# Norm factors as exp(-0.5 ln) on ScalarE, and half of the first weight block as the first transfer

## The chip, the cores and the metric

The kernel runs on one core of a Trainium2 chip. The metric is the device time of one execution in microseconds (us). Every execution starts with all inputs in HBM and ends when all outputs are in HBM. A core has five engines that run their own instruction streams and meet only at semaphores: TensorE (PE, matmuls), VectorE (DVE), ScalarE (ACT), GpSimd (POOL) and SyncE (SP, which here issues nearly all DMAs).

## The reference

One layer of a hybrid decoder over 1032 tokens (1024 of a prompt, 8 sample tokens), width 1024, all in float32:

```
def rmsnorm(x, g):
    y = xf * lax.rsqrt(jnp.mean(xf * xf, axis=-1, keepdims=True) + EPS)
    return y * g

z = rmsnorm(x, g_mix) @ w_in                      # 1024 -> 2048
q, k, v, lru_x, lru_g, sc_b, sc_c, sc_u = split(z)
a_out = sliding window attention with sinks (8 query heads, 2 KV heads)
b_out = RG-LRU(conv4(lru_x)) * gelu(lru_g)
c_out = sc_b * conv3(sc_c * sc_u)
x = x + concat(rmsnorm(a_out), rmsnorm(b_out), rmsnorm(c_out)) @ w_out
up = rmsnorm(x, g_ffn) @ w_up                     # 1024 -> 5632
x = x + (silu(gt) * u) @ w_down                   # u, gt = conv3(up), 2816 -> 1024
y = rmsnorm(x, g_final)
```

There are six rmsnorms: of the input (x), of the three branches (A, B, C), before the feed-forward part (X) and the final one. Each needs one factor per token, 1/sqrt(mean + eps). The caches and states are outputs too.

## The kernel before

**Tiling.** Features lie on the 128 partitions, tokens on the free axis; the 1032 tokens are three tiles of 344. Each float32 matrix product is done as three passes of a short type: a weight block and an activation are each split into a high part (written by ACT, `hi`, L550) and a remainder (written by DVE, `w_lo_ffn`, L869), and PE sums high*high, high*remainder and remainder*high. A "job" is one output block of 128 features by one tile: 24 matmuls of 344 columns for a depth of 1024. Weight blocks of 512 KB come through three raw buffers (`load_slot`, L401) in a fixed order.

**Order.** Every engine's instruction list is written out by hand. PE does jobs of the input projection (slots 0 to 15), from slot 10 on woven in with 16 attention units, then 24 jobs of the output projection, then a loop over the feed-forward part, then the last down projection with the final norm.

**Start.** SP issues the first x tile in four parts of two feature blocks, with weight block 0 between part 0 and part 1 (L411 to L415), then weight block 1 (L416), then x tiles 1 and 2 (L418), then more weights. ACT makes the high part of x (times the gain, L572) for k = 0 and 1, then that of weight block 0 in two halves (L576, L577), then k = 2 to 7, then block 1 (`hi(1)`, L579). DVE makes the remainders: x for k = 0, 1 (L880), both halves of weight block 0 (L901, L903), x for k = 2 to 6, block 1 (L869), x for k = 7. PE's first job waits for the first half's remainder (`w0_lo_half`) and for each k of x (`h_ready`, L1572); its second job needs block 1.

**Norm factors.** The norm is applied after the matmul, in the evacuation (`evac`, L884, times `rstd`). Its steps: squares on ACT (L553, L581, L585), a tree of adds on DVE (`sq_tree`, L853), a matmul with a block of ones on PE (L1629, or L1798 at the end), a square root on ACT (`root`, L555, or `fin_root`, L817), and a reciprocal on DVE (`reciprocal`, L861, or `fin_reciprocal`, L1430). The factors are called x0 to x2, B0 to B2, A0 to A2, C0 to C2, X0 to X2 after norm and tile: 15 in all, and three of the final norm. The next ones-matmul into the same PSUM bank waits for the square root (`read_a`).

**End.** For each of the 24 last groups PE does six matmuls; DVE adds the result to x (`last_down_evac`, L1427) and adds up squares (`fin_add`, L1443); ACT squares (L809) and, for most blocks of tiles 0 and 1, applies the gain (L814). The square root of tile 0 stands behind square (1, 2) on ACT, and its reciprocal behind evacuation (1, 4) on DVE; those of tile 1 likewise in tile 2. PE may be at most four groups ahead of DVE's evacuations, and its sum over blocks 0 to 3 of a tile stands between two groups. POOL scales tile 0 and most of tile 1 (L521), DVE the rest (`fin_scale`, L1447), and SP writes y in twelve parts.

**Table loads.** ACT reads its functions from a table that holds one set of them. The compiler puts a load (ACT_TABLE_LOAD in the trace, at the line of the function that needs it) before an activation whose function is not in the set that is loaded. Line 564 and line 830 are one-column square roots that bring the load forward. The kernel also uses Exp and Ln for the decay constants (L591, L592), Sigmoid (L598), Tanh (L605), Exp (L606, L642), Sqrt (L610), Gelu (L614) and Silu (L759); Copy and Square need no load anywhere in the trace.

Of the kernel before, what the change touches and what calls it, by code (L numbers as in the profile page):

```python
# [29 lines left out]
P = 128  # L30
# [182 lines left out]
def build(nc, dram, outs):  # L213
    ctx = ExitStack()
    with ctx:
# [144 lines left out]
        w0_hi_half, w0_lo_half = sem("w0_hi_half"), sem("w0_lo_half")  # L360
        h_hi_ready, h_ready = sem("h_hi_ready"), sem("h_ready")
        job_done, job_read = sem("job_done"), sem("job_read")
        task_done, read_a, read_v = sem("task_done"), sem("read_a"), sem("read_v")
# [14 lines left out]
        fin_sq_ready, fin_added, fin_sum_done, fin_root_done = sem("fin_sq_ready"), sem("fin_added"), sem("fin_sum_done"), sem("fin_root_done")  # L378
# [19 lines left out]
        def _(sp):  # L398
# [12 lines left out]
            for p in range(4):  # L411
                k = slice(2 * p, 2 * p + 2)
                sp.dma_start(x_sb[:, k, tile(0)], dram["x"][:, k, tile(0)]).then_inc(x0_landed[p], 16)
                if p == 0:
                    load_slot(0, Z_BLOCK[0])  # L415
# [111 lines left out]
        def _(act):  # L527
# [27 lines left out]
            def root(name, dst, width):  # L555

                act.wait_ge(task_done, done_at(name))
                nc.scalar.activation(dst, (side_ps if name in SIDE else task_ps)[:, 0:TW], ACT.Sqrt, bias=eps[:, 0:1],
                                     scale=1.0 / width).then_inc(read_a, 1)

# [3 lines left out]
            nc.scalar.activation(small[:, 63:64], eps[:, 0:1], ACT.Sqrt)  # L564
            act.wait_ge(const_landed, 16)
            for t in range(NT):
                if t:
                    act.wait_ge(x_landed[t], 16)
                for k in range(KD):
                    if t == 0 and k % 2 == 0:  # L570
                        act.wait_ge(x0_landed[k // 2], 16)
                    nc.scalar.activation(h_hi[:, k, tile(t)], x_sb[:, k, tile(t)], ACT.Copy,  # L572
                                         scale=gain_mix[:, k:k + 1]).then_inc(h_hi_ready, 1)
                    if t == 0 and k == 1:
                        act.wait_ge(raw_landed[0], 16)
                        nc.scalar.activation(w_hi[0][:, 0:KD * P // 2], raw[0][:, 0:KD * P // 2], ACT.Copy).then_inc(w0_hi_half, 1)  # L576
# [6 lines left out]
            root(("norm", "x", 0), rstd[:, tile(0)], D)  # L583
# [3 lines left out]
            root(("norm", "x", 1), rstd[:, tile(1)], D)  # L587
            root(("norm", "x", 2), rstd[:, tile(2)], D)
# [46 lines left out]
            for t in range(NT):  # L635
                root(("norm", "B", t), rstd_b[:, tile(t)], 2 * P)
# [61 lines left out]
            for i in range(UNITS):  # L698
                if i >= 2:
                    probs_t_copy(i - 2)  # L700
                if i == 8:
                    square_a(0)
                if i == 10:
                    act.wait_ge(kv_stored, 16 * 2)
                    root(("norm", "A", 0), rstd_a[0], HG * P)
                if i == 13:
                    square_c(0)
                    merged_ab(0)
                if i == 14:
                    root(("norm", "C", 0), rstd_c[0], 2 * P)  # L710
# [15 lines left out]
            root(("norm", "A", 1), rstd_a[1], HG * P)  # L726
            probs_t_copy(UNITS - 1)
            hi(OUT_SLOT0 + 3)
            for o in range(NT * KD):
                if o:  # L730
                    hi(OUT_SLOT0 + o + 3)
                if o == 2:
                    square_c(1)
                    merged_ab(1)
                if o == 4:
                    square_c(2)
                if o == 3:
                    square_a(2)
                    root(("norm", "C", 1), rstd_c[1], 2 * P)
                if o == 5:  # L740
                    merged_c(1)
                    root(("norm", "A", 2), rstd_a[2], HG * P)
                if o == 8:
                    root(("norm", "C", 2), rstd_c[2], 2 * P)
                if o == 9:
                    merged_ab(2)
                if o == 11:
                    merged_c(2)
                if o in X2_AT:
                    x2_hi(*X2_AT[o])  # L750
                if o == 18:
                    root(("norm", "X", 0), rstd[:, tile(0)], D)
            root(("norm", "X", 1), rstd[:, tile(1)], D)
            x2_hi(2, 0, KD)
            root(("norm", "X", 2), rstd[:, tile(2)], D)
# [74 lines left out]
            nc.scalar.activation(small[:, 62:63], eps[:, 0:1], ACT.Sqrt)  # L830
# [7 lines left out]
            for t in range(NT):  # L838
                for m in range(KD):
                    fin_square(t, m)  # L840
                    if t and m == 2:
                        fin_root(t - 1)
                    if t < NT - 2 or t == NT - 2 and m < FIN_POOL:
                        fin_gain(t, m)
            fin_root(NT - 1)

        @block.vector
        def _(dve):
# [48 lines left out]
            x_split(0, range(2))  # L898
            h0_, h1_ = slice(0, KD * P // 2), slice(KD * P // 2, KD * P)
            dve.wait_ge(w0_hi_half, 1)  # L900
            V.tensor_tensor(w_lo[0][:, h0_], raw[0][:, h0_], f32(w_hi[0][:, h0_]), ALU.subtract).then_inc(w0_lo_half, 1)  # L901
            dve.wait_ge(w_hi_ready, 1)
# [7 lines left out]
            reciprocal(("norm", "x", 0), rstd[:, tile(0)])  # L910
# [7 lines left out]
            reciprocal(("norm", "x", 1), rstd[:, tile(1)])  # L918
            evac(2, k_sb)
            evac(3, x_pad[:, 3:])  # L920
            reciprocal(("norm", "x", 2), rstd[:, tile(2)])
# [168 lines left out]
            for j in range(len(FIRST_JOBS), FILL_JOB0):  # L1090
                s, t = z_job(j)
                if 28 <= j < 30:
                    reciprocal(("norm", "B", j - 28), rstd_b[:, tile(j - 28)])
# [119 lines left out]
            for i in range(UNITS):  # L1213
# [3 lines left out]
                if i == 0:  # L1217
                    reciprocal(("norm", "B", NT - 1), rstd_b[:, tile(NT - 1)])
# [8 lines left out]
                if i == 10:  # L1227
                    reciprocal(("norm", "A", 0), rstd_a[0])
                    a_scale(0)
# [8 lines left out]
                if i == 14:  # L1238
                    reciprocal(("norm", "C", 0), rstd_c[0])
                    dve.wait_ge(w_lo_ready, OUT_SLOT0)  # L1240
                    w_lo_ffn(OUT_SLOT0)
# [14 lines left out]
            for o in range(NT * KD):  # L1256
# [9 lines left out]
                if o == 0:  # L1266
                    reciprocal(("norm", "A", 1), rstd_a[1])
                    w_lo_ffn(OUT_SLOT0 + 3)
# [8 lines left out]
                if o == 4:  # L1277
                    reciprocal(("norm", "C", 1), rstd_c[1])
                    c_scale(1)
                if o == 6:  # L1280
                    c_lo(1)
                if o == 7:
                    reciprocal(("norm", "A", 2), rstd_a[2])
                if o == 8:
                    a_scale(2)
                if o == 9:
                    reciprocal(("norm", "C", 2), rstd_c[2])
# [8 lines left out]
                if o == 20:  # L1296
                    reciprocal(("norm", "X", 0), rstd[:, tile(0)])
# [55 lines left out]
            reciprocal(("norm", "X", 1), rstd[:, tile(1)])  # L1353
            carry_in(0, pad_g)
            carry_in(1, pad_u)
            for f in range(len(FIRST_JOBS)):
                s, t = FIRST_JOBS[f]
                if f == 4:
                    reciprocal(("norm", "X", 2), rstd[:, tile(2)])
# [69 lines left out]

            def fin_reciprocal(t):  # L1430
                dve.wait_ge(fin_root_done, t + 1)
                V.reciprocal(rstd[:, tile(t)], rstd[:, tile(t)]).then_inc(fin_rstd_ready, 1)  # L1432
# [79 lines left out]
            for t in range(NT):  # L1512
                for m in range(KD):
# [3 lines left out]
                    if t and m == 4:  # L1517
                        fin_reciprocal(t - 1)
# [3 lines left out]
            fin_reciprocal(NT - 1)  # L1522
# [6 lines left out]
        def _(pe):  # L1529
# [255 lines left out]
            def fin_sum(n):  # L1785
# [10 lines left out]
                if t and ms[0] == 0:  # L1796
                    pe.wait_ge(fin_root_done, t)
# [112 lines left out]
```

## Time and profile before

| | |
|---|---|
| time, median of 3 runs | 1124.78 us (1124.31 to 1125.24) |
| profiled execution, own time | 1124.28 us |
| span in it, first to last instruction | 1122.5 us |
| PE busy | 1099.5 us (98%) |
| PE weight loads busy | 1069.2 us (95%) |
| DVE busy | 795.8 us (71%) |
| ACT busy | 332.8 us (30%) |
| POOL busy | 18.8 us (2%) |
| mean granted TensorE clock | 0.996 |

The span is what the trace shows; the execution's own time is 1.8 us more. PE is nearly always busy, so time can only change where PE is not, in its first 13 us and in the last 15 us, or where a change makes PE wait. Matmuls overlap, so the start-to-start distance of two of them (0.156 us at the full clock for 344 columns) says more than the length of one.

### The profile page before, as it was taken

Reading aid. Unit: us, or ns where it says so; the run is one execution under the profiler, and the core shown is the slowest. Engines: PE = TensorE matmul, PEld = TensorE weight load, DVE = VectorE, ACT = ScalarE, POOL = GpSimd, SP = SyncE. Lnnn points to the kernel's source line nnn. Section 1 sums busy time; section 2 is a strip of 40 time slices with the busy share of each in tenths; the row PEclk is TensorE's granted clock in tenths of the full one; section 3 lists DMA queues with packets and bytes.
Section 4 is the critical chain, followed back from the end, with each engine's and each line's share of the span. In section 5 each row is a group of like instructions: output and inputs, shape, how many; then the busy total and the mean of one; then the engine's idle time right before and its main releaser. Section 6 shows DMA issues by size and latency. Waiting matters only on the chain.

```text
span 1122.5 us, 18120 instructions
## 1 busy us (share of the span) xinstructions
PE 1099.5 (98%) x6996; PEld 1069.2 (95%) x6996; DVE 795.8 (71%) x1524; ACT 332.8 (30%) x538; POOL 18.8 (2%) x30
## 2 busy tenths in 40 slices
PE   7999999999999999999999999999999999999995
PEld 6999988888999999999999999999999999999994
DVE  6963788998977866757666667565666667576778
ACT  7443445576456211111111111111111111111243
POOL 0000000000000000000000000000000000000004
PEclk9999999999999999999999999999999999999998
DMA  6311210125442111111111111111111111111104
GB/s 250 103 38 34 94 39 20 38 77 201 140 147 79 39 57 39 40 54 47 47 37 56 50 44 37 56 37 56 37 56 37 56 37 42 52 53 42 38 16 151
DMA packets 25178, 72.17 MB, mean 64 GB/s; under 512 B 3472, under 2 KB 10000, under 8 KB 25104
## 3 DMA queue, kind: packets, MB, share of 16 engines
q1 hardware_dynamic: 24992, 71.45, 18.5%
q8 instruction: 28, 0.46, 0.2%
q10 hardware_dynamic: 144, 0.15, 0.1%
q14 instruction: 14, 0.11, 0.0%
HBM read 66.76 MB, written 5.87 MB: 65 GB/s over the span
## 4 chain that ended last, share of the span: by engine, by line
PE 90%; DVE 6%; ACT 1%; issue 1%; DMA 1%; SPq 0%; DVEq 0%; ACTq 0%
PE psum L1538 70%; PE psum L1745 7%; PE psum L1575 2%; PE psum L1604 2%; PE psum L1606 2%; PE psum L1605 2%; PE psum L1691 1%; PE psum L1641 1%; PE psum L1681 1%; DMA x_sb<-in_x 1%; PE psum L1629 1%; PE psum L1591 1%; DVE zb L1432 0%; DVE att L1443 0%; DVE zb L975 0%
## 5 line engine op out<-in xcount | busy, mean ns | idle before, releaser
L1538 PE MATMUL psum<-h_hi,w_hi 128*128 128x344 f32 x1176 | 379.2, 322 | 0.5 <-DVE zb L1308 0.5
L1538 PE MATMUL psum<-h_lo,w_hi 128*128 128x344 f32 x1176 | 376.2, 320 | 0.0
L1538 PE MATMUL psum<-h_hi,w_lo 128*128 128x344 f32 x1176 | 376.1, 320 | 0.0
L550 ACT ACTIVATE w_hi<-raw 128x1024 fp32r<-128x1024 f32 x88 | 93.1, 1058 | 447.6 <-PE psum L1538 424.2
L1538 PEld LDWEIGHTS psum<-h_hi,w_hi 128*128 128x128 f32 x1176 | 221.2, 188 | 1.9 <-issue 0.8
L1538 PEld LDWEIGHTS psum<-h_lo,w_hi 128*128 128x128 f32 x1176 | 221.1, 188 | 0.9
L1538 PEld LDWEIGHTS psum<-h_hi,w_lo 128*128 128x128 f32 x1176 | 221.4, 188 | 0.0
L1349 DVE TENSOR_TENSOR x_sb<-psum,x_sb 128x344 f32<-128x344 f32 x240 | 121.6, 515 | 79.6 <-PE psum L1538 79.5
L1538 PE MATMUL psum<-act_hi,w_hi 128*128 128x344 f32 x480 | 153.9, 321 | 1.0 <-DVE x_sb L1349 1.0
L1538 PE MATMUL psum<-act_hi,w_lo 128*128 128x344 f32 x480 | 154.5, 322 | 0.0
L1538 PE MATMUL psum<-act_lo,w_hi 128*128 128x344 f32 x480 | 153.7, 320 | 0.0
L869 DVE TENSOR_TENSOR w_lo<-raw,w_hi 128x1024 fp32r<-128x1024 f32 x87 | 106.1, 1219 | 8.8 <-ACT w_hi L550 8.7
L1310 DVE TENSOR_TENSOR zb<-psum,zb 128x336 f32<-128x336 f32 x44 | 22.4, 508 | 114.2 <-PE psum L1538 111.3
L1538 PEld LDWEIGHTS psum<-act_hi,w_hi 128*128 128x128 f32 x480 | 90.3, 188 | 1.3 <-DVE x_sb L1349 1.3
L1538 PEld LDWEIGHTS psum<-act_lo,w_hi 128*128 128x128 f32 x480 | 90.4, 188 | 0.0
L1538 PEld LDWEIGHTS psum<-act_hi,w_lo 128*128 128x128 f32 x480 | 90.2, 188 | 0.0
L1308 DVE TENSOR_TENSOR zb<-psum,zb 128x344 f32<-128x344 f32 x88 | 44.7, 511 | 28.3 <-PE psum L1538 27.2
L975 DVE SCALAR_TENSOR_TENSOR zb<-zb,const 128x1048 f32<-128x1048 f32 x43 | 56.3, 1310 | 5.5 <-DVE zb L974 0.2
L977 DVE SCALAR_TENSOR_TENSOR zb<-zb,const 128x1024 f32<-128x1024 f32 x43 | 55.3, 1285 | 5.5 <-DVE zb L975 0.2
L766 ACT ACTIVATE act_hi<-zb 128x1032 fp32r<-128x1032 f32 x20 | 21.4, 1068 | 96.3 <-DVE zb L1338 92.2
L759 ACT ACTIVATE zb<-zb 128x1048 f32<-128x1048 f32 x22 | 23.8, 1081 | 79.1 <-DVE zb L979 79.1
L642 ACT ACTIVATE att<-att,small 128x256 f32<-128x256 f32 (+1 forms) x64 | 30.9, 484 | 42.3 <-DVE small L1033 42.3
(240 smaller groups left out, 1560.7 us busy)
## 6 DMA issues: line engine op xcount, KB each, us to landing
raw<-in_w SPq DMA_DIRECT2D x106, 512.0 KB, 3.2
x_sb<-in_x SPq DMA_DIRECT2D x8, 516.0 KB, 4.9
out_y<-x_sb SPq DMA_DIRECT2D x12, 344.0 KB, 2.5
x_sb<-in_x SPq DMA_DIRECT2D x2, 1376.0 KB, 11.4
x_sb<-in_x SPq DMA_DIRECT2D x4, 344.0 KB, 5.4
zb<-in_ck SPq DMA_DIRECT2D x1, 512.0 KB, 3.6
zb<-in_cv SPq DMA_DIRECT2D x1, 512.0 KB, 4.5
out_k_old<-in_k_keep SPq DMA_DIRECT2D x1, 508.0 KB, 5.8
```

Source lines behind the costliest of these rows:

```text
L550: nc.scalar.activation(split_hi[split_of(s)][:, :], raw[s % RAW][:, :], ACT.Copy).then_inc(w_hi_ready, 1)
L642: nc.scalar.activation(probs[b][:, c, low:], probs[b][:, c, low:], ACT.Exp, bias=neg_max[b][:, c:c + 1], accum_out=sums[b][:, c:c + 1])
L759: nc.scalar.activation(y_g, y_g, ACT.Silu).then_inc(silu_done, 1)
L869: V.tensor_tensor(split_lo[split_of(s)][:, :], raw[s % RAW][:, :], f32(split_hi[split_of(s)][:, :]), ALU.subtract).then_inc(w_lo_ready, 1)
L975: link(V.scalar_tensor_tensor(out=tmp, in0=pad[:, 1:1 + YC], scalar=w(1), in1=tmp, op0=ALU.mult, op1=ALU.add))
L977: V.scalar_tensor_tensor(out=out[:, 0:SEQ], in0=pad[:, 2:2 + SEQ], scalar=w(2), in1=tmp[:, 0:SEQ], op0=ALU.mult, op1=ALU.add)
L1308: V.tensor_tensor(pad[:, 2 + t * TW:2 + (t + 1) * TW], src, scale, ALU.mult).then_inc(job_read, 1)
L1349: V.tensor_tensor(x_sb[:, m, tile(t)], down_ps[d % 4], x_sb[:, m, tile(t)], ALU.add).then_inc(down_read, 1)
L1538: ins = mm(out, a, b, start=(at == 0), stop=(at == n - 1))
L1575: ins = mm(first_ps[f], a, b[:, k, tile(t)], start=(at == 0), stop=(at == 3 * KD - 1))
L1604: mm(out, wh, h_hi[:, k, tile(t)], start=(k == 0), stop=False)
L1745: ins = mm(out, a, b, start=(at == 0), stop=(at == 3 * KD - 1))
```

## The change

Two edits. First, each factor is now two activations on ACT: Ln of mean + eps, then Exp of -0.5 times that; DVE's reciprocal goes, and DVE only waits for the second activation (`rstd_ready`). The one-column activations that bring a table load forward become Ln. Second, weight block 0 is loaded as two halves of 256 KB, of which the first is SP's first transfer and the second goes between x parts 0 and 1; ACT makes its first half's high part before it touches x, and DVE its remainder before the remainders of x.

```
+            def factor(name, dst, width):
 
                 act.wait_ge(task_done, done_at(name))
-                nc.scalar.activation(dst, ..., ACT.Sqrt, bias=eps[:, 0:1],
+                nc.scalar.activation(dst, ..., ACT.Ln, bias=eps[:, 0:1],
                                      scale=1.0 / width).then_inc(read_a, 1)
+                act.wait_ge(read_a, read_at(name))
+                nc.scalar.activation(dst, dst, ACT.Exp, scale=-0.5).then_inc(rstd_ready, 1)
...
-            def reciprocal(name, dst):
-                dve.wait_ge(read_a, read_at(name))
-                link(V.reciprocal(dst, dst))
+            def factor_wait(name):
+                dve.wait_ge(rstd_ready, read_at(name))
```

All 15 calls of `root` become `factor` and all 15 of `reciprocal` become `factor_wait`, in the same places. The final norm:

```
-            def fin_root(t):
+            def fin_factor(t):
 
                 act.wait_ge(fin_sum_done, sum(u <= t for u, _ in FIN_GROUPS))
-                nc.scalar.activation(rstd[:, tile(t)], task_ps[:, 0:TW], ACT.Sqrt, bias=eps[:, 0:1],
-                                     scale=1.0 / D).then_inc(fin_root_done, 1)
+                nc.scalar.activation(rstd[:, tile(t)], task_ps[:, 0:TW], ACT.Ln, bias=eps[:, 0:1],
+                                     scale=1.0 / D).then_inc(fin_log_done, 1)
+                act.wait_ge(fin_log_done, t + 1)
+                nc.scalar.activation(rstd[:, tile(t)], rstd[:, tile(t)], ACT.Exp, scale=-0.5).then_inc(fin_rstd_ready, 1)
...
-                    if t and m == 4:
-                        fin_reciprocal(t - 1)
             dve.wait_ge(fin_rstd_ready, NT - 1)
             for m in range(FIN_POOL, KD):
                 fin_scale(NT - 2, m)
-            fin_reciprocal(NT - 1)
             dve.wait_ge(fin_rstd_ready, NT)
...
                 if t and ms[0] == 0:
-                    pe.wait_ge(fin_root_done, t)
+                    pe.wait_ge(fin_log_done, t)
```

The start, on SP, ACT and DVE:

```
             for p in range(4):
                 k = slice(2 * p, 2 * p + 2)
+                if p < 2:
+                    n = slice(p * KD * P // 2, (p + 1) * KD * P // 2)
+                    sp.dma_start(raw[0][:, n], w_dram[Z_BLOCK[0]][:, n]).then_inc((w0_landed, raw_landed[0])[p], 16)
                 sp.dma_start(x_sb[:, k, tile(0)], dram["x"][:, k, tile(0)]).then_inc(x0_landed[p], 16)
-                if p == 0:
-                    load_slot(0, Z_BLOCK[0])
             load_slot(1, Z_BLOCK[1])
...
-            nc.scalar.activation(small[:, 63:64], eps[:, 0:1], ACT.Sqrt)
+            nc.scalar.activation(small[:, 63:64], eps[:, 0:1], ACT.Ln)
+            act.wait_ge(w0_landed, 16)
+            nc.scalar.activation(w_hi[0][:, 0:KD * P // 2], raw[0][:, 0:KD * P // 2], ACT.Copy).then_inc(w0_hi_half, 1)
             act.wait_ge(const_landed, 16)
...
                     if t == 0 and k == 1:
                         act.wait_ge(raw_landed[0], 16)
-                        nc.scalar.activation(w_hi[0][:, 0:KD * P // 2], raw[0][:, 0:KD * P // 2], ACT.Copy).then_inc(w0_hi_half, 1)
                         nc.scalar.activation(w_hi[0][:, KD * P // 2:], raw[0][:, KD * P // 2:], ACT.Copy).then_inc(w_hi_ready, 1)
...
-            nc.scalar.activation(small[:, 62:63], eps[:, 0:1], ACT.Sqrt)
+            nc.scalar.activation(small[:, 62:63], eps[:, 0:1], ACT.Ln)
...
-            x_split(0, range(2))
             h0_, h1_ = slice(0, KD * P // 2), slice(KD * P // 2, KD * P)
             dve.wait_ge(w0_hi_half, 1)
             V.tensor_tensor(w_lo[0][:, h0_], raw[0][:, h0_], f32(w_hi[0][:, h0_]), ALU.subtract).then_inc(w0_lo_half, 1)
+            x_split(0, range(2))
             dve.wait_ge(w_hi_ready, 1)
```

## Rows read from the trace of the kernel before

**Rows 1.** The page's first part: busy time, share of the span, instructions.
```profile
PE 1099.5 (98%) x6996; PEld 1069.2 (95%) x6996; DVE 795.8 (71%) x1524; ACT 332.8 (30%) x538; POOL 18.8 (2%) x30
```

**Rows 2.** PE's waits: who waited <- for whom: us in total, times, longest.
```profile
PE psum L1798 <- DVE att L1443: 2.3, 2, 2.1
...
PE psum L1575 <- DVE h_lo L880: 0.5, 1, 0.5
...
PE psum L1629 <- DVE x_sb L859: 0.3, 1, 0.3
PE psum L1538 <- DVE act_lo L869: 0.3, 1, 0.3
...
PE psum L1745 <- DVE h_lo L1188: 0.2, 1, 0.2
```

**Rows 3.** Timeline, 0 to 14 us: start, length, engine, line, [idle before <- releaser].
```profile
4.73 1.05 ACT L572 ACTIVATE h_hi<-x_sb,const 128x344 fp32r<-128x344 f32 x2 [1.97 <-DMA x_sb<-in_x]
5.99 0.63 ACT L576 ACTIVATE w_hi<-raw 128x512 fp32r<-128x512 f32 x1 [0.21 <-DMA raw<-in_w]
7.45 0.62 PE L1575 MATMUL psum<-h_hi,w_hi 128*128 128x344 f32 x1 [7.45 <-DVE w_lo L901]
10.11 1.06 ACT L550 ACTIVATE w_hi<-raw 128x1024 fp32r<-128x1024 f32 x1
11.20 1.23 DVE L869 TENSOR_TENSOR w_lo<-raw,w_hi 128x1024 fp32r<-128x1024 f32 x1 [0.81 <-ACT w_hi L550]
12.34 0.57 DVE L880 SCALAR_TENSOR_TENSOR h_lo<-x_sb,const,h_hi 128x344 fp32r<-128x344 f32 x1
12.97 0.43 PE L1575 MATMUL psum<-h_hi,w_hi 128*128 128x344 f32 x1 [0.53 <-DVE h_lo L880]
```

**Rows 4.** Timeline, 1104 us to the end.
```profile
1104.06 0.53 ACT L820 ACTIVATE zb<-psum,eps 128x344 f32<-128x344 f32 x1
...
1106.47 2.29 DVE L1432 RECIPROCAL zb<-zb 128x344 f32<-128x344 f32 x1
...
1110.10 0.51 DVE L1427 TENSOR_TENSOR x_sb<-psum,x_sb 128x344 f32<-128x344 f32 x1
...
1111.08 1.43 PE L1798 MATMUL psum<-att,ones 128*128 128x344 f32 x4 [2.08 <-DVE att L1443]
1112.54 0.55 ACT L820 ACTIVATE zb<-psum,eps 128x344 f32<-128x344 f32 x1 [1.42 <-PE psum L1798]
...
1115.46 3.99 DVE L1447 SCALAR_TENSOR_TENSOR x_sb<-x_sb,const,zb 128x344 f32<-128x344 f32 x8
```

**Rows 5.** L409 alone, the issue at 3.40 us (weight block 1).
```profile
DMA to landing us min/median/max: 6.7/6.7/6.7
```

**Rows 6.** L863 alone: count, duration ns min/median/max, first and last start.
```profile
L863 DVE RECIPROCAL zb<-zb x12: 2292/2296/2303, 27.1 to 371.1; 128x344 f32<-128x344 f32 x12
```

**Rows 7.** ACT's groups of instructions by line and shape: count, busy us, mean ns.
```profile
L695 ACT ACTIVATE att<-x_sb 128x344 f32<-128x344 f32 x24 | 11.5, 480 | 0.1
```

**Rows 8.** Timeline of ACT, 39 to 64 us.
```profile
39.38 1.28 ACT L591 ACT_TABLE_LOAD   x1
...
40.89 1.28 ACT L592 ACT_TABLE_LOAD   x1
...
61.59 1.15 ACT L605 ACTIVATE x_sb<-x_sb,small 128x1032 f32<-128x1032 f32 x1
62.74 1.28 ACT L606 ACT_TABLE_LOAD   x1
```

**Rows 9.** Timeline of ACT and DVE, 26 to 35 us.
```profile
26.07 4.89 ACT L585 ACTIVATE zb<-x_sb 128x2752 f32<-128x2752 f32 x2
27.07 2.29 DVE L863 RECIPROCAL zb<-zb 128x344 f32<-128x344 f32 x1
29.83 2.49 DVE L858 TENSOR_TENSOR zb<-zb 128x1376 f32<-128x1376 f32 x2
32.79 1.31 DVE L869 TENSOR_TENSOR act_lo<-raw,act_hi 128x1024 fp32r<-128x1024 f32 x1
```

More of the change, by code:

```diff
@@ L553, in square @@
                 nc.scalar.activation(dst, src, ACT.Square).then_inc(sq_ready, 1)
-            def root(name, dst, width):
+            def factor(name, dst, width):
                 act.wait_ge(task_done, done_at(name))
-                nc.scalar.activation(dst, (side_ps if name in SIDE else task_ps)[:, 0:TW], ACT.Sqrt, bias=eps[:, 0:1],
+                nc.scalar.activation(dst, (side_ps if name in SIDE else task_ps)[:, 0:TW], ACT.Ln, bias=eps[:, 0:1],
                                      scale=1.0 / width).then_inc(read_a, 1)
+                act.wait_ge(read_a, read_at(name))
+                nc.scalar.activation(dst, dst, ACT.Exp, scale=-0.5).then_inc(rstd_ready, 1)
             act.dma_start(const[:, :], dram["const"]).then_inc(const_landed, 16)
             act.wait_ge(consts_made, 2)
-            nc.scalar.activation(small[:, 63:64], eps[:, 0:1], ACT.Sqrt)
+            nc.scalar.activation(small[:, 63:64], eps[:, 0:1], ACT.Ln)
+            act.wait_ge(w0_landed, 16)
+            nc.scalar.activation(w_hi[0][:, 0:KD * P // 2], raw[0][:, 0:KD * P // 2], ACT.Copy).then_inc(w0_hi_half, 1)
             act.wait_ge(const_landed, 16)
@@ L582, in _ @@
                     hi(2)
-            root(("norm", "x", 0), rstd[:, tile(0)], D)
+            factor(("norm", "x", 0), rstd[:, tile(0)], D)
             for t in range(1, NT):
@@ L586, in _ @@
             hi(3)
-            root(("norm", "x", 1), rstd[:, tile(1)], D)
-            root(("norm", "x", 2), rstd[:, tile(2)], D)
+            factor(("norm", "x", 1), rstd[:, tile(1)], D)
+            factor(("norm", "x", 2), rstd[:, tile(2)], D)
             act.wait_ge(lam_ready, 1)
@@ L635, in _ @@
             for t in range(NT):
-                root(("norm", "B", t), rstd_b[:, tile(t)], 2 * P)
+                factor(("norm", "B", t), rstd_b[:, tile(t)], 2 * P)
             def exps(u):
@@ L704, in _ @@
                     act.wait_ge(kv_stored, 16 * 2)
-                    root(("norm", "A", 0), rstd_a[0], HG * P)
+                    factor(("norm", "A", 0), rstd_a[0], HG * P)
                 if i == 13:
@@ L709, in _ @@
                 if i == 14:
-                    root(("norm", "C", 0), rstd_c[0], 2 * P)
+                    factor(("norm", "C", 0), rstd_c[0], 2 * P)
                 if i == 15:
@@ L725, in _ @@
             hi(OUT_SLOT0 + 2)
-            root(("norm", "A", 1), rstd_a[1], HG * P)
+            factor(("norm", "A", 1), rstd_a[1], HG * P)
             probs_t_copy(UNITS - 1)
@@ L751, in _ @@
                 if o == 18:
[L752 to L753 removed]
+                    factor(("norm", "X", 0), rstd[:, tile(0)], D)
+            factor(("norm", "X", 1), rstd[:, tile(1)], D)
             x2_hi(2, 0, KD)
[L755 removed]
+            factor(("norm", "X", 2), rstd[:, tile(2)], D)
             def silu(n, i=None):
@@ L829, in _ @@
             silu(NF - 1)
-            nc.scalar.activation(small[:, 62:63], eps[:, 0:1], ACT.Sqrt)
+            nc.scalar.activation(small[:, 62:63], eps[:, 0:1], ACT.Ln)
             hi(END_SLOT0 + 5)
@@ L909, in _ @@
             x_split(2, range(KD))
-            reciprocal(("norm", "x", 0), rstd[:, tile(0)])
+            factor_wait(("norm", "x", 0))
             evac(0, k_sb)
@@ L1092, in _ @@
                 if 28 <= j < 30:
-                    reciprocal(("norm", "B", j - 28), rstd_b[:, tile(j - 28)])
+                    factor_wait(("norm", "B", j - 28))
                 if s in LX_SLOTS:
@@ L1217, in _ @@
                 if i == 0:
-                    reciprocal(("norm", "B", NT - 1), rstd_b[:, tile(NT - 1)])
+                    factor_wait(("norm", "B", NT - 1))
                 if i == 2:
@@ L1296, in _ @@
                 if o == 20:
-                    reciprocal(("norm", "X", 0), rstd[:, tile(0)])
+                    factor_wait(("norm", "X", 0))
             V.memset(pad_g[:, 0:2], 0.0)
@@ L1352, in _ @@
             w_lo_ffn(FFN_SLOT0 + 2)
-            reciprocal(("norm", "X", 1), rstd[:, tile(1)])
+            factor_wait(("norm", "X", 1))
             carry_in(0, pad_g)
@@ L1358, in _ @@
                 if f == 4:
-                    reciprocal(("norm", "X", 2), rstd[:, tile(2)])
+                    factor_wait(("norm", "X", 2))
                 ffn_evac(FFN_JOB0 + f, t, (pad_g, pad_u)[s], None, first_ps[f])
```

43 lines of the change are left out of this document (20 added, 23 removed).

## The prediction

> **What bounds the kernel now.** I read the page's busy times first: PE is busy for 1099.5 of 1122.5 us [rows 1], so the load of no other engine counts by itself. PE ran 6996 matmuls in that time, 0.157 us each, which is its pace where nothing holds it. What can change is where PE is not at work, and that is three places. Its own waits come next [rows 2]: apart from the start they are small, 2.3 us for the last sums of squares, 0.5, 0.3, 0.3 and 0.2 us. Then the timeline of the start: the first matmul is at 7.45 us, and the job stalls again until 12.97 us [rows 3]. Then the timeline of the end: the last down projection's matmuls are over at 1109.00 us (1111.08 less 2.08 us idle), and what follows is a chain of sums, square root, reciprocal, scaling and output, 13.5 us long [rows 4]. The share of DVE (71%) and ACT (30%) says nothing on these; the reader is to see that a factor's cost is a latency in a chain, and that it is on the path at the end and almost nowhere else.
>
> **The start.** What it is meant to move: the first half's high part waits for the whole 512 KB at 5.99 us [rows 3]. In the new order 256 KB are in front of x part 0 (352 KB) and 256 KB behind. The two together, 864 KB, have landed by 5.99 us; from part 0's landing (4.73) to block 0's (5.99) 512 KB took 1.26 us, 0.41 MB per us. So the half, being 96 KB less than part 0, lands about 0.24 us before 4.73, at 4.5, and part 0 0.63 us later than now, at 5.35. Then: high part of the half 4.5 to 5.1 (0.63 us), its remainder to 5.85; x k = 0 high 5.4 to 5.9, remainder to 6.5. PE starts at about 6.5 instead of 7.45, 0.95 us sooner. But the same job stops at k = 7: its remainder is made behind that of weight block 1 (11.20 to 12.43), which waits for ACT at 10.11 [rows 3]. That in turn waits for the landing: block 1 is issued at 3.40 and lands 6.7 us later, at 10.1 [rows 5]. The same bytes lie ahead of it in either order, and one more DMA issue (SP issues every 0.5 us, a part of x takes 0.9 us to move) doesn't empty the queue. So PE waits at k = 7 until 12.97 us again, for some 1.5 to 2 us instead of 0.53, and the second job can't start without block 1's remainder either. The 0.95 us go into a longer wait: I take 0, with the ends -0.5 us (block 1 lands sooner) and +0.3 us (twice as many, shorter packets for block 0, one more issue). The moved instructions are on ACT and DVE in stretches where both wait for data, and ACT's k = 2 can still start at 7.05, as its data lands no sooner.
>
> **One factor, in latency.** Now: square root 0.55 us [rows 4], reciprocal 2.30 us on DVE [rows 6]. After: Ln, which I price as the square root (same form, same bank, bias from `eps`), and Exp of 344 columns, which the trace doesn't show at that width; the nearest row is a Square of 128x344 in 480 ns without pointer operands [rows 7], and I take 0.48. The wait of ACT for its own Ln costs a few hundredths. So 0.55 + 0.48 against 0.55 + 2.30: 1.8 us less, and 2.3 us of DVE's time less for each of 15 factors and three at the end (41 us, hidden behind PE nearly everywhere), against 0.5 us more on ACT. The bounds of Exp are 0.4 and 0.6 us; that is 0.1 us on the path.
>
> **Does Exp need a table load of its own?** This decides the case, and the trace answers by half. At L591 Exp, behind a square root, brings one load and Ln at L592 right behind it another [rows 8]. So the loads are not chosen with an eye on the next function; one set for both would have saved the second. But that is Exp first. Tanh at L605 stands behind Sigmoid without a load, and only Exp at L606 has one [rows 8]: a set that is in is kept as long as it has the function. Here Ln comes first, by the one-column activation at L564 and at L830, so what counts is whether the set that Ln brings holds Exp too. No row has Ln followed by Exp. If it does, all 15 factors, the exponentials of the attention between them and the decay constants run without a load, and the kernel loses most of its loads (the pairs around A0 and C0 too). If it doesn't, each factor has up to two, 1.28 us each [rows 8], the first of them ahead of ACT's wait, the second between Ln and Exp. I take one set, with little to spare.
>
> The Trainium skill, "ScalarE: Activation LUTs", section "Table sets: the hidden batching unit", says that one set holds both exp and ln, and that ln and then exp takes one load. By it the sum is the forecast's. The skill's "ScalarE activation tables: per-element evaluation and per-set limits", section "Table sets in the compiler and the runtime", says that the loads are placed for the longest run; by that L591 and L592 would share one, and the trace has two [rows 8], so here the measurement decides and the chance stays near a half.
>
> **Between start and end.** (1) Around 27 to 35 us the reciprocal of x0 (27.07, 2.29 us) delays the tree of x1 to 29.83 and weight block 2's remainder to 34.10 [rows 9], and PE waits 0.3 us for it [rows 2]. Without it DVE is at that tree at 27.5, and then waits for ACT's square, which ends at 26.07 + 2.45 = 28.5, now 0.5 us later for the Exp ahead of it: 29.0. That is 0.8 us sooner than 29.83, so the 0.3 us go. (2) The waits of 0.2 us (remainder of C, tile 0) and 0.3 us (tree of A1) [rows 2] stand behind C0's reciprocal in a stretch in which DVE is never idle; they go too, 0.5 us. At the other factors DVE's wait can't cost more than the reciprocal did. The ones-matmuls wait for Ln alone. Middle: -0.8 us, bounds 0 and -1.1.
>
> **The end.** The reciprocal of tile 1 at 1106.47 to 1108.76 keeps DVE from evacuations m = 5 and 6; m = 7 is at 1110.10 and the last sum on PE at 1111.08 [rows 4]. Without it DVE is abreast of PE: m = 7 is evacuated when PE is done, 1109.0 to 1109.5, its square on ACT takes to 1110.0, the add of m = 6 on DVE as well. The four matmuls of the sum (1.43 us) run 1110.0 to 1111.4, Ln to 1112.0, Exp to 1112.45, and DVE's eight scalings start at 1112.5 instead of 1115.46. The rest (3.99 us of scaling, then 3.05 us of output) is unchanged: -3.0 us. POOL starts tile 1 when its factor is there, ACT's 1104.06 + 0.53 + 0.48 = 1105.1 instead of 1108.8, so it's out of DVE's way earlier as well. Bounds: -1.8 us (only the last factor's own latency: something else is late, such as ACT's squares) and -3.5 us.
>
> **Sum.** 0 - 0.8 - 3.0 = -3.8 us on the profiled execution's own 1124.28 us: 1120.5. The median of the runs before is 0.5 us above that execution, so 1121.0 us, with its own range 1119.8 to 1122.8.
>
> **Rivals.** *Two loads for each factor* (this one ends slower). A factor then takes 0.55 + 1.28 + 0.48 from Ln's start, 2.3 us, still under the 2.85 of now, but ACT is held for 3.6 us. Where it decides: in the first stretch ACT's square of x1 stands behind x0's Exp, 1.76 us later, 30.3; the tree starts 0.5 us after the 29.83 of now, and PE's wait grows by 0.5 to 0.6 us. At the end ACT has squares (2, 3) to (2, 7) behind tile 1's factor: from 1104.1 two loads, Ln and Exp last to about 1107.8, so PE's sum over blocks 0 to 3, which waits for (2, 3), comes about 1 us late, and before the last Ln there is one load behind the last square. I get +0.4 us there, between -0.6 and +2. With -0.5 in the middle: +0.5 us, 1125.3, and from 1124.2 to 1127. For it: the two loads of L591 and L592. Against: the order, as above. The skill's page on LUTs, section "What ACT_TABLE_LOAD costs", adds a drain of 1.38 us to each switch; here an activation starts 0.01 us behind its load. By that page this rival would be dearer by about 3 us.
>
> *The start counts.* If block 1 landed sooner by as much as PE starts sooner, another 0.95 us: 1120.0. Against it: the landing in [rows 5] and the bytes ahead of it.
>
> *PE falls back to its half clock in the longer gap at the start.* From 7.45 to 12.44 us PE did 21 matmuls; at 0.157 us they would take 3.3 us, so the start at the low clock costs 1.7 us. A second time gives 1122.7 with one set and 1127 with two. Against it: at the end PE is idle for 2.08 us too [rows 4], and the mean clock over the span is 0.996; nothing in the trace shows a fall after so short a gap.
>
> **How the numbers follow.** What this kernel's measurement can tell from no change is about 0.2%, 2.25 us. One set, as summed: 0.51, of which 0.04 ends within 2.25 us. Two loads for each factor: 0.36, of which 0.08 slower by over 2.25 us. The start counts: 0.05. Half clock again: 0.08, of which 0.03 faster, 0.03 within and 0.02 slower. Faster 0.55, same 0.35, slower 0.10. The range takes in both large cases: 1119.8 to 1126.2 us.
>
> **What will show it.** In the changed kernel: the number of ACT_TABLE_LOADs (a third of now, or nearly twice as many), and whether one stands between Ln and Exp; PE's first matmul at 6.5 and again one at about 13.0; DVE's eight last scalings at 3 us less than 1115.46; PE's wait at 34 us gone. I am wrong if the loads come, if PE's k = 7 doesn't wait for block 1, or if the last evacuations don't catch up with PE.

## The result: 1.7 us slower, and where it stands in the profile after

The changed kernel takes 1126.41 us (median of 20) against 1124.68 us (median of 20 of the kernel before): ratio 1.0015, interval 1.0008 to 1.0021. So it is slower, by less than the 0.2% that the prediction took for no change; I had forecast 1121.0 us, and the range of 1119.8 to 1126.2 us ends just below what was measured. One of the 20 executions ran at a granted clock of 0.656 and took 1543.91 us; it is in the median (1126.40 without it), not in the ratio. The profiled execution takes 1126.63 us with a span of 1124.9 us, 2.4 us more than the span before. The two profiled executions lie further apart than the medians (1.7 us), as that of before was 0.4 us under its median and this one is 0.2 us over, so the traces together show 0.6 us too much.

The page's busy times, then ACT's table loads from its groups of instructions (count | busy us, mean ns | idle before):

```profile
PE 1101.8 (98%) x6996; PEld 1070.2 (95%) x6996; DVE 757.1 (67%) x1506; ACT 374.8 (33%) x582; POOL 18.5 (2%) x30
...
L562 ACT ACT_TABLE_LOAD x15 | 19.2, 1283 | 0.3
L559 ACT ACT_TABLE_LOAD x14 | 18.0, 1283 | 0.2
...
L827 ACT ACT_TABLE_LOAD x3 | 3.8, 1283 | 0.1
L824 ACT ACT_TABLE_LOAD x2 | 2.6, 1283 | 0.0
```

DVE is busy for 38.7 us less than before [rows 1], nearly what the 18 reciprocals took (18 x 2.30 = 41 us). ACT is busy for 42.0 us more. L562 and L827 are the Exp of the factors, L559 and L824 their Ln: each of the 18 Exps has a load of its own, and 16 of the 18 Lns. With 12 elsewhere that is 46 loads; the kernel before has 20.

PE's waits (who <- for whom: us in total, times, longest):

```profile
PE psum L1574 <- DVE h_lo L886: 7.0, 2, 6.8
PE psum L1797 <- DVE att L1445: 2.8, 3, 1.3
...
PE psum L1744 <- DVE h_lo L1194: 0.9, 2, 0.7
...
PE psum L1628 <- DVE zb L865: 0.5, 1, 0.5
```

No wait of [rows 2] is gone (the two of 0.3 us stand further down in this view, unchanged; that of 0.5 us, at k = 7, is 0.24 us and stands in the first line beside the start's 6.8). Two have grown: beside the 0.2 us of L1744 there is a second one of 0.7, and L1797 went from 2.3 to 2.8 us in three pieces. L1628 for `zb` (0.5 us) is new. To see what each costs I set the start of the same matmul in both traces side by side:

| matmul | before | after | later by |
|---|---|---|---|
| the first | 7.45 | 6.80 | -0.65 |
| k = 7 of the first job | 12.97 | 13.46 | +0.49 |
| first behind the sums of x1 | 34.16 | 35.28 | +1.1 |
| first of the wait of L1744 | 293.87 | 296.10 | +2.2 |
| the last sum of squares | 1111.08 | 1114.16 | +3.1 |
| (DVE's last scalings) | 1115.46 | 1118.00 | +2.5 |

Ahead of the end it hardly moves between the rows of the table: +2.36 us at matmul 1870 (296 us before) and +2.35 us at 1093 us. The one step beside them is 0.2 us near 275 us; the kernel with nothing but the new start has it too (0.3 us), so it is not of the factors. In this pair of executions, then, the time is lost in three places: the first 13 us, the factor at 27 us and one near 290 us. The end, where I saw the gain, gives back nothing: losses and gains of over a microsecond each meet there.

Timeline of the start (start, length, engine, line, [idle before <- releaser]), against [rows 3]:

```profile
4.48 0.63 ACT L569 ACTIVATE w_hi<-raw 128x512 fp32r<-128x512 f32 x1 [1.74 <-DMA raw<-in_w]
5.47 1.05 ACT L577 ACTIVATE h_hi<-x_sb,const 128x344 fp32r<-128x344 f32 x2 [0.36 <-DMA x_sb<-in_x]
...
6.80 0.62 PE L1574 MATMUL psum<-h_hi,w_hi 128*128 128x344 f32 x1 [6.80 <-DVE h_lo L886]
...
10.61 1.06 ACT L551 ACTIVATE w_hi<-raw 128x1024 fp32r<-128x1024 f32 x1
...
13.46 0.43 PE L1574 MATMUL psum<-h_hi,w_hi 128*128 128x344 f32 x1 [0.24 <-DVE h_lo L886]
```

ACT begins with the half at 4.48 us and with x at 5.47, and PE starts 0.65 us sooner. It still stops at k = 7, behind weight block 1's remainder, which is 0.5 us later than before.

Timeline of the first factor and of what stands behind it, against [rows 9]:

```profile
26.14 0.55 ACT L559 ACTIVATE zb<-psum,eps 128x344 f32<-128x344 f32 x1 [0.73 <-PE psum L1628]
26.71 1.28 ACT L562 ACT_TABLE_LOAD   x1
28.00 0.49 ACT L562 ACTIVATE zb<-zb 128x344 f32<-128x344 f32 x1
28.40 4.89 ACT L589 ACTIVATE zb<-x_sb 128x2752 f32<-128x2752 f32 x2
...
30.92 2.50 DVE L864 TENSOR_TENSOR zb<-zb 128x1376 f32<-128x1376 f32 x2 [1.88 <-ACT zb L589]
...
34.13 0.82 PE L1628 MATMUL psum<-zb,ones 128*128 128x344 f32 x2 [0.47 <-DVE zb L865]
```

The squares of x1, at 26.07 us before, start at 28.40, behind a load and Exp; DVE, which had its reciprocal there, is now idle for 1.88 us waiting for them, and PE for 0.47 us.

Timeline near 290 us, before and after:

```profile
288.13 0.53 ACT L558 ACTIVATE zb<-psum,eps 128x344 f32<-128x344 f32 x1
288.56 1.05 ACT L550 ACTIVATE w_hi<-raw 128x1024 fp32r<-128x1024 f32 x1
```

```profile
288.92 1.28 ACT L559 ACT_TABLE_LOAD   x1
...
290.78 1.28 ACT L562 ACT_TABLE_LOAD   x1
...
292.47 1.04 ACT L551 ACTIVATE w_hi<-raw 128x1024 fp32r<-128x1024 f32 x1
...
293.55 1.23 DVE L875 TENSOR_TENSOR w_lo<-raw,w_hi 128x1024 fp32r<-128x1024 f32 x1 [3.99 <-ACT w_hi L551]
...
295.11 0.93 DVE L1194 TENSOR_TENSOR h_lo<-zb,h_hi 128x344 fp32r<-128x344 f32 x2
...
296.10 0.42 PE L1744 MATMUL psum<-h_hi,w_hi 128*128 128x344 f32 x1 [0.73 <-DVE h_lo L1194]
```

This is the best place to read what a load costs on engines other than its own. Behind the factor ACT has the high part of a weight block, now 3.6 us behind the factor's start instead of 0.43. DVE waits 3.99 us for it, and what DVE has behind that, the remainder `h_lo`, is what PE waits for. The factor itself is not in this chain; its instructions only stand in front of it.

Timeline of the end, against [rows 4]:

```profile
1106.74 1.28 ACT L824 ACT_TABLE_LOAD   x1
...
1108.61 1.28 ACT L827 ACT_TABLE_LOAD   x1
...
1111.35 0.84 PE L1797 MATMUL psum<-att,ones 128*128 128x344 f32 x2 [1.33 <-DVE att L1445]
1114.16 1.42 PE L1797 MATMUL psum<-att,ones 128*128 128x344 f32 x4 [1.03 <-DVE att L1445]
1114.22 1.28 ACT L824 ACT_TABLE_LOAD   x1
1115.62 0.55 ACT L824 ACTIVATE zb<-psum,eps 128x344 f32<-128x344 f32 x1
1116.19 1.28 ACT L827 ACT_TABLE_LOAD   x1
1117.48 0.49 ACT L827 ACTIVATE zb<-zb 128x344 f32<-128x344 f32 x1
1118.00 3.99 DVE L1449 SCALAR_TENSOR_TENSOR x_sb<-x_sb,const,zb 128x344 f32<-128x344 f32 x8 [1.53 <-ACT zb L827]
```

Tile 1's factor holds ACT for 3.6 us ahead of its squares, and the middle sum waits 1.33 us for them. The last factor, from Ln's start to the scalings, takes 2.38 us instead of 2.92. Of its two loads the first lies in the time in which PE still sums (1114.22 to 1115.50), the second on the path.

### The profile page after: what moved, and what is told of

It is laid out like the page before. It is cut to its first block, busy times and chain, and to the rows that moved or that the text cites. A ratio compares the mean times of both kernels' runs of the same rounds, so it can differ in the third digit from the quotient of the medians.

```text
span 1124.9 us, 18147 instructions
## 1 busy us (share of the span) xinstructions
PE 1101.8 (98%) x6996; PEld 1070.2 (95%) x6996; DVE 757.1 (67%) x1506; ACT 374.8 (33%) x582; POOL 18.5 (2%) x30
## 4 chain that ended last, share of the span: by engine, by line
PE 88%; DVE 5%; ACT 3%; issue 2%; DMA 1%; SPq 0%; DVEq 0%; ACTq 0%
PE psum L1537 69%; PE psum L1744 5%; PE psum L1574 3%; PE psum L1603 2%; PE psum L1604 2%; PE psum L1605 2%; PE psum L1680 1%; PE psum L1690 1%; PE psum L1640 1%; DMA raw<-in_w 1%; PE psum L1628 1%; PE psum L1590 1%; ACT w_hi L551 1%; DVE w_lo L875 0%; DVE zb L981 0%
```

## The experiments

My theory after the result: the compiler has a load for Ln and one for Exp at each factor; with one set for both the forecast's gains in the middle and at the end come true, less 0.5 us that the start edit costs. The rivals: one set holds both but the time would be no better, since ACT has become what is late; or the start edit is free, and the 0.5 us are chance.
### One set for Ln and Exp, new start and old

```
+            def table(n):
+                nc.scalar.add_instruction(mybir.InstLoadActFuncSet(
+                    name=nc.get_next_instruction_name(), act_func_set_id=n))
...
+            table(6)
             act.wait_ge(consts_made, 2)
             nc.scalar.activation(small[:, 63:64], eps[:, 0:1], ACT.Ln)
...
+                table(6)
                 nc.scalar.activation(r_a, r_a, ACT.Exp, ...)      # the decays
```

> The changed kernel with its table loads placed by hand: one set that holds both Ln and Exp is loaded where the first factor needs it and kept, so no load stands between Ln and Exp. Theory 1 (the loads cost what the change should have won): the time falls from 1126.4 to about 1121.4 us, which is the kernel before less 0.8 in the middle and 3.0 at the end, plus 0.5 lost at the start; PE's waits at 34, 261 and 296 us are gone and DVE's last eight scalings start near 1113. Rival (the loads lie in ACT's idle time; what costs is that ACT now does two activations and DVE waits for them, and the start): not under 1125 us.

Measured: 1120.30 us, ratio 0.9962 (0.9948 to 0.9975): 1.1 us less than the theory had, half of it because the start costs nothing; and of the three waits named only those at 34 and 296 us went, the one at 261 us stayed. The same with the start of the kernel before:

> Both: one table set by hand and the start of the kernel before. Theory 1: 1120.9 us, 3.8 under the kernel before. Rival (loads not the cost): not under 1124.7 us. If e1 is as theory 1 and this isn't 0.5 under it, the two parts don't add.

Measured: 1120.39 us, ratio 0.9963 (0.9949 to 0.9977), and not 0.5 us under the kernel with the new start. The trace of the first, ACT's groups and the timeline of the end:

```profile
L532 ACT ACT_TABLE_LOAD x12 | 15.4, 1283 | 1.4 <-PEq L1892 1.2
L565 ACT ACTIVATE zb<-zb 128x344 f32<-128x344 f32 x12 | 5.9, 492 | 0.4
```

```profile
1109.12 1.42 PE L1809 MATMUL psum<-att,ones 128*128 128x344 f32 x4 [1.03 <-DVE att L1457]
1110.58 0.55 ACT L835 ACTIVATE zb<-psum,eps 128x344 f32<-128x344 f32 x1 [1.41 <-PE psum L1809]
1111.16 0.49 ACT L838 ACTIVATE zb<-zb 128x344 f32<-128x344 f32 x1
1111.68 3.99 DVE L1461 SCALAR_TENSOR_TENSOR x_sb<-x_sb,const,zb 128x344 f32<-128x344 f32 x8 [1.11 <-ACT zb L838]
```

12 loads instead of 46, and 6.1 us less. The factor alone, Ln 0.55 and Exp 0.49 us, is what I had priced; the scalings start 3.8 us ahead of [rows 4]. That the compiler's loads turn the gain into a loss is thereby shown, and that ACT itself has become the limit is refuted.

### The start alone, the factors alone

Before, with nothing but the new order of the first transfers and of the work on them:

> The kernel before with the start of the changed one (half of weight block 0 first, x second) and nothing else. Theory 1 (the start edit costs, as weight block 1 lands later and the first job's last k waits for it): 1125.2 us, 0.5 us more than before, PE at k = 7 at 13.46 instead of 12.97 us. Rival (the 0.5 us of the profiled execution are chance or come from ACT's Ln): 1124.7 us, no change; a second rival (PE's earlier start counts): 1124.0 us.

Measured: 1124.98 us, ratio 1.0002 (0.9993 to 1.0011). After, with the old start (the loads as the compiler places them):

> The changed kernel with the start of the kernel before: only the factors by Ln and Exp, table loads by the compiler. Theory 1: 1125.9 us, the changed kernel less 0.5; its waits at 34 and 296 us stay. Rival (start edit free): 1126.4 us as the changed kernel.

Measured: 1126.32 us, ratio 1.0015 (1.0006 to 1.0025). That is the rival's number, so the whole 1.7 us is the factors'. The start edit, in three pairs, is +0.4 us (alone, against before, between theory and rival), +0.1 us (after against factors only), and -0.1 us (the two kernels with one set): nothing that can be told from zero. In the start-only kernel the first matmul is at 7.08 us, and:

```profile
13.36 0.42 PE L1577 MATMUL psum<-h_hi,w_hi 128*128 128x344 f32 x1 [1.47 <-DVE h_lo L882]
```

PE's idle time before k = 7 has grown from 0.53 to 1.47 us: the matmul ahead of it comes 0.54 us sooner than before, and k = 7 itself 0.39 us later. The earlier start became a longer wait. Behind that wait the matmuls start 0.16 us apart from the second on, as before it; PE's pace did not fall for the 1.47 us.

### Where the loads cost

From the kernel with one set and the old start (1120.39 us), two loads per factor put back, in one part at a time. First the 15 factors ahead of the end (and the load between the two functions of the decay constants, which the compiler has too, so that there are 41 loads, its 46 less the five of the end):

```
+                if name != ("norm", "x", 0):
+                    table(5)
                 act.wait_ge(task_done, done_at(name))
                 nc.scalar.activation(dst, ..., ACT.Ln, ...)
+                table(0)
                 act.wait_ge(read_a, read_at(name))
```

> Start of the kernel before, loads placed by hand: the first 15 factors with a load ahead of Ln and one between Ln and Exp (as the compiler places them), the three of the final norm with one set. Theory (each place has its own price, they add): the two loads cost about 1.9 us in the first 15, by PE's waits near 34 and 295 us (0.7 and 1.0) and a small one, and the end gains about 3.3: 1126.3 - 4.0 (the end's part of what lies between the kernels with two loads and with one set) = about 1122.9 us. Rival (a late PE in the middle makes no difference to the end, as it is absorbed by slack): 1120.4 us.

Measured: 1122.90 us, ratio 0.9983 (0.9974 to 0.9992), 2.5 us over the kernel that it is made from. Matmul by matmul it is 0.4 us later at k = 7, 1.6 us behind x1's sums and 2.9 us near 295 us, and no more after that: the same two places as in the changed kernel. The 0.4 us at k = 7 are none of the loads': PE does not wait there in this execution, its matmuls were at the slower pace of the start until 12.8 us (see the last section). The other 13 factors, with as many loads, cost nothing that the trace shows.

Then the three factors of the end, by the same edit there:

> The converse: one set for the first 15 factors, two loads for each of the final norm's. Theory: 1120.4 + 4.0 = about 1124.0 us (between 1123.2 and 1124.6), and with the kernel above the two excesses over 1120.4 add to the 5.9 us of the factors with the compiler's loads. Rival (the loads at the end lie in ACT's waits for PE's sums): under 1122 us.

Measured: 1124.19 us, ratio 0.9996 (0.9987 to 1.0005), 3.8 us over. The two excesses make 6.3 us; factors only is 5.9 us over the same kernel. PE's timeline of this run at the end:

```profile
1098.24 0.85 PE L1810 MATMUL psum<-att,ones 128*128 128x344 f32 x2 [0.46 <-DVE att L1458]
...
1108.52 0.84 PE L1810 MATMUL psum<-att,ones 128*128 128x344 f32 x2 [1.30 <-DVE att L1458]
```

Three single pieces of it. A superfluous load ahead of the last Ln, ahead of ACT's wait for the last sum:

```
+                if t == NT - 1:
+                    table(6)
                 act.wait_ge(fin_sum_done, sum(u <= t for u, _ in FIN_GROUPS))
```

> The kernel with one set and the old start (1120.4 us), with one superfluous load of the same set ahead of the last Ln of the final norm. Theory (a load ahead of ACT's wait runs beside PE's sum of squares): no change, 1120.4 to 1120.7 us. Rival (each load at the end costs its 1.28 us): 1121.7 us.

Measured: 1120.25 us, ratio 0.9962 (0.9948 to 0.9976): no cost. One between the last Ln and its Exp:

```
                     scale=1.0 / D).then_inc(fin_log_done, 1)
+                if t == NT - 1:
+                    table(6)
                 act.wait_ge(fin_log_done, t + 1)
```

> The same, with the superfluous load between the last Ln and its Exp. Theory: the whole 1.28 us are on the path, 1121.7 us. Rival (with a drain beside each load, 2.66 us): 1123.1 us; rival (hidden): 1120.4 us.

Measured: 1121.78 us, ratio 0.9973 (0.9963 to 0.9983), +1.4 us. Both of these at tile 1's factor (`t == 1`):

> The same, with two superfluous loads at the final norm's factor of tile 1 (ahead of Ln and between Ln and Exp), none at the others. Theory (ACT's squares of tile 2 stand behind them, and PE's sum over blocks 0 to 3 waits for the square of block 3 while its last group waits behind that sum): 1.0 to 1.8 us more, about 1121.9 us. Rival (the squares catch up before the last group): 1120.4 us.

Measured: 1122.15 us, ratio 0.9977 (0.9968 to 0.9986), +1.75 us. The timelines, first of the load ahead of Ln, then of the one behind it:

```profile
1108.90 1.28 ACT L531 ACT_TABLE_LOAD   x1
1110.30 0.55 ACT L835 ACTIVATE zb<-psum,eps 128x344 f32<-128x344 f32 x1
```

```profile
1110.56 0.55 ACT L833 ACTIVATE zb<-psum,eps 128x344 f32<-128x344 f32 x1 [1.41 <-PE psum L1809]
1111.12 1.28 ACT L531 ACT_TABLE_LOAD   x1
1112.42 0.49 ACT L838 ACTIVATE zb<-zb 128x344 f32<-128x344 f32 x1
```

The same instruction of 1.28 us costs 0 where ACT would wait anyway and its full length between Ln and Exp at the last factor. At tile 1 the two cost 1.75 us together (what each costs there was not tried), and PE waits 1.30 us for the squares behind the pair. 1.4 and 1.75 us are 3.15 of the 3.8. At tile 0, in the run with all of them, the sum waits 0.46 us, and the matmul there is 0.6 us later against before than the one at 1093 us; that makes up the rest. It was read from the trace, not tried by itself.

### What is left at the start

With either start PE's k = 7 stands behind weight block 1's remainder, which DVE makes ahead of x's k = 7. The kernel with one set and the old start, with the two changed about:

```
-            x_split(0, range(2, 7))
+            x_split(0, range(2, KD))
             w_lo_ffn(1)
-            x_split(0, range(7, KD))
```

> One set, start of the kernel before, and DVE makes the remainder of x for k = 7 ahead of that of weight block 1 instead of behind it. Theory (the first job is held at k = 7 only by that order, and PE's second job by block 1): PE does k = 7 from 12.4 on and starts its second job when block 1's remainder is there, at 12.5 to 12.9: 0.5 us less, 1119.9 us. Rival (block 1's remainder then is late by as much): 1120.4 us.

Measured: 1120.03 us, ratio 0.9963 (0.9949 to 0.9976). The same with the new start:

> The same order of DVE with the start of the changed kernel. Theory (block 1 lands no sooner, so an earlier first job counts for nothing in any order): no better than the kernel above, 1119.9 to 1120.4 us. Rival (the k = 7 order alone kept the new start from paying): 1119.3 us or less.

Measured: 1119.68 us, ratio 0.9956 (0.9942 to 0.9970): the fastest kernel of this study, 4.9 us ahead of the one before. k = 7 comes at 12.80 and 12.70 us without a wait, and the gain over 12.84 and 13.06 us is no more than that; the medians say 0.4 and 0.6 us, and these differences are within their intervals. So is the 0.35 us between the two kernels, which lies between what theory and rival had for the second. Neither pair of forecasts is decided by these runs.

## Why the prediction was wrong

**Does Exp need a load of its own: here it failed.** The step is "I take one set, with little to spare". The rows that I had, a load at L591 and one at L592 [rows 8], were the ones to go by; I set them aside because there Exp came first. The compiler's choice has no such order: L562 and L559 have 15 and 14 loads. That both functions fit in one set was true and beside the point, since each got a load of its own; which set a load brings, the trace does not tell. The Trainium skill, "ScalarE: Activation LUTs", section "Table sets: the hidden batching unit", says that one set holds exp and ln. The runs agree: under hand-written loads of one set both work, with 12 loads in all. Its other statement there, that ln and then exp take one load, isn't what this kernel's compiled program does (2 per factor), and the measurement decides.

**One factor: right.** Ln 0.55 us, Exp 0.49 against 0.48 us.

**The sum for one set: right within half a us, in the middle in part by luck.** Measured with the old start, matmul by matmul and last at DVE's scalings: start -0.1 (forecast 0), middle -0.7 (-0.8), end -3.3 (-3.0), together -4.2 against -3.8; with the new start +0.1, -0.5 and -3.3. The end has 0.3 us more because PE's sum over tile 0 at 1102.84 us waited 0.20 us for DVE in the kernel before; the prediction has no wait there, and these matmuls come 0.36 us sooner with one set. The rest of the end is the forecast's: the last sum 1.1 us sooner against what is ahead of it, the last factor 1.8 us shorter. In the middle the wait at 34 us went; the matmul behind it comes 0.6 us sooner against the one at 33 us, for a wait that the trace of before has at 0.3. That made up for the 0.5 us forecast behind C0's reciprocal, of which nothing came. Those waits of 0.2 and 0.3 us did not go:

```profile
PE psum L1640 <- DVE x_sb L877: 0.3, 1, 0.3
...
PE psum L1756 <- DVE h_lo L1206: 0.2, 1, 0.2
```

These are PE's waits in the kernel with one set and the new start. Both hang on one remainder, that of C for tile 0, which PE waits for at 258 us and behind which A1's tree stands on DVE without a pause. DVE makes it at 257.13 us in the kernel before; the two lines below it are of the kernel with one set:

```profile
257.13 0.94 DVE L1188 TENSOR_TENSOR h_lo<-zb,h_hi 128x344 fp32r<-128x344 f32 x2 [0.36 <-ACT h_hi L680]
```

```profile
254.61 0.60 ACT L665 ACTIVATE att<-psum 128x512 f32<-128x512 f32 x1 [2.15 <-PE psum L1702]
256.56 0.94 DVE L1206 TENSOR_TENSOR h_lo<-zb,h_hi 128x344 fp32r<-128x344 f32 x2 [0.83 <-ACT h_hi L694]
```

The prediction says that DVE is never idle in this stretch. In the kernel before it was, for 0.36 us, just ahead of this remainder, for ACT's high part. With the reciprocal gone the wait grew to 0.83 us, and the remainder is no sooner against PE's own matmuls (it comes 0.57 us sooner, and they come 0.58 us sooner). ACT in turn has the high part behind a copy that waits 2.15 us for PE's transposes (L1702). So PE's own order sets this time, as the trace has it; no run tried it by itself.

**The rival with two loads: the right mechanism, the wrong sizes.** It had +0.5 us, 1125.3; measured is +1.7. Against before, by the table above: start +0.5 in this execution (0 by the three pairs of medians), middle +1.9 where I had put about 0, end +0.2 where I had +0.4. The term that was mis-sized is the middle. At 34 us I had 0.5 to 0.6 us, and the trace has 0.6; but I then took the 0.5 us of C0 off again, which was never to be had, and near 290 us I had nothing, where it costs 1.0 us (the last 0.2 us are those near 275 us, not of the factors). The rival's own range reached 1127 us and holds the result; the forecast's range cut it off at 1126.2. The sentence that failed is "DVE's wait can't cost more than the reciprocal did". It holds for DVE's wait for the factor. It leaves out what ACT has queued behind the factor, a weight block's high part, for which DVE waited 3.99 us. I had named ACT being held for 3.6 us, and followed it at 27 us and at the end, not at the other factors. At the end the loads ate the whole 3.3 us: 0.6 at tile 0, about 1.5 at tile 1, 1.4 between the last Ln and Exp.

**The drain.** The Trainium skill, "ScalarE: Activation LUTs", section "What ACT_TABLE_LOAD costs", would have a switch of sets cost 1.28 us and a drain of 1.38 us. The load itself is as it says. The drain isn't in the trace: in the kernel after, at the last factor, the load for Exp begins 0.02 us behind Ln's end (1115.62 + 0.55) and Exp 0.01 us behind the load's (1116.19 + 1.28). From the last sum's start to DVE's scalings it is 3.84 us there (1114.16 to 1118.00) and 2.56 us with one set (1109.12 to 1111.68): the switch on the path costs 1.28 us, its load and no more. The superfluous load of the same set is no switch; it cost 1.4 us by the medians.

**The start: right in the result and in the main reason.** ACT began with the half at 4.48 us (4.5 forecast) and PE started at 6.80 us (6.5): DVE's remainder of x began at 6.08 us instead of 5.9, and PE came 0.15 us behind its end. k = 7 waited for block 1 again. That ACT's k = 2 could still start at 7.05 us was wrong, it was 7.54, as the next part of x landed 0.5 us later; it cost nothing, since ACT was done ahead of block 1's landing. That landing, for which I took 10.1 us, was at 10.0 to 10.3 us in the nine traces with the old start and at 10.2 to 10.6 in the four with the new one: on average 0.3 us later, which is the bound that the prediction gave to the side of a loss. The medians do not tell it from zero.

**The other rivals.** That the start counts is refuted in the kernel as compiled: the start alone is no gain. A fall of PE's clock in the longer wait did not come, as the start-only kernel shows with its 1.47 us. What the kernel after shows is another thing, a longer stretch at the lower pace ahead of that wait.

## What to carry to other kernels

Before two functions of ScalarE are put in turn, count the table loads that the compiled kernel has for them; that one set holds both does not mean that one load serves both, and writing the loads out was worth 6.1 us here, where the change as compiled lost 1.7. Price a load by its place: nothing ahead of a wait that lasts longer, its full length between two steps of a chain, and elsewhere by what the engine has queued behind it for others. A transfer order that brings the first matmul forward buys nothing while the block that gates the same job lands no sooner.

## What the runs showed of the hardware that I had not expected

The time at which PE's first matmuls go to full pace moves by itself. They start 0.286 us apart, which is 344 columns at 1.2 GHz, and later 0.156 us apart, which is the level of 2.4 GHz (344 columns alone would be 0.143 us), while the windows of the profile give a granted clock of 1.00 all along. In the kernel before, the first is at 7.45 us and the pace changes near 10.5 us; in the start-only kernel 7.08 and 9.8; in the kernel after 6.80 and 12.7. The kernel after, as a window of 2 us (PE busy, matmuls, then the granted clock) and as matmuls:

```profile
10.00:12.00 2.00, 2.00 (x9) 1.00 1.07 387
```

```profile
12.39 0.49 PE L1574 MATMUL psum<-h_hi,w_hi 128*128 128x344 f32 x1
...
12.90 0.32 PE L1574 MATMUL psum<-h_hi,w_lo 128*128 128x344 f32 x1
```

Over all thirteen profiles it lies between 9.8 and 12.8 us, in no order with the first matmul. So in the kernel after the sooner start was spent mostly on matmuls at the lower pace: PE's wait at k = 7 was only 0.24 us there, against 1.47 in the start-only kernel, where block 1 arrived at nearly the same time (ACT begins with it at 10.61 and 10.50 us). Where the lower pace lasts longest it sets k = 7 by itself, so the first 13 us of one trace differ from those of another by up to half a microsecond with no edit behind it. What sets the time stays open; no run was made for it.
